# Moving a cache copy, page loads and the samples' row turning across the stages of a hybrid decoder step

### What was edited?

1. The copy of the old window rows inside HBM (4064 KB) leaves `prompt_attention`. It becomes 8 copies of 508 KB, one in each of the first 8 rounds of SP's gate loop in `rwkv`; the copy of the new rows follows the loop.
2. ACT takes the value of gate unit 5 right after the square root, and that of unit 6 between the third and the fourth exponential.
3. SP issues the first 9 pages ahead of the compression weights, and the weights as 8 pieces of 256 KB, two for each of the first four chunk states.
4. The stores of branch A and of the samples' states count on a semaphore `kept` that outlives the stage; DVE waits for it in `compress`, behind its first two sorted sequences.
5. 16 of the 64 pages of `prompt_attention` are loaded at the end of SP's list in `compress`.
6. The samples' rows are loaded at the start of `prompt_attention` and turned by PE near its end; DVE copies them behind its last tile.
7. Branch B is stored in two parts, the last one from SP and ACT, on a semaphore `ob_stored` that SP and ACT wait for in `tail`.
8. In `tail` ACT issues 4 of SP's pages for the other four samples, so SP has 20 and ACT 20.

```diff
@@ rwkv, SP @@
                     if 1 <= u < NGATE - 2:
                         sp.dma_start(wgate[:, u % 2], io["w_gates"][u % 2, u // 2 + 1]).then_inc(wgate_in[u % 2], 16)
+                    if u < NB:
+                        sp.dma_start(io["win_s"][u, 0:508], io["win_cache"][u, TS:512]).then_inc(win_dma, 16)
+                sp.dma_start(io["win_s"][:, 508:512], io["kvw"][TPR:T, :].rearrange("(b t) n -> b t n", b=NB)
+                             ).then_inc(win_dma, 16)
                 sp.wait_ge(e3_free, 1)
                 sp.dma_start(S0, io["wkv_in"]).then_inc(s0_in, 16)
                 sp.dma_start(table[:], io["page_table"]).then_inc(table_in, 16)
+                sp.wait_ge(table_in, 16)
+                sp.wait_ge(bonus_mm, 4)
+                pages_ahead(sp, 1, 0, 9, pages_in, 1)
                 sp.wait_ge(ops_ready, 1)
-                for g in (slice(0, HD), slice(HD, P)):
-                    sp.dma_start(w1[g], io["cmp_w1"][g, :, :, g]).then_inc(cw_in, 16)
+                for n in range(4):
+                    sp.wait_ge(s_out, n + 1)
+                    for g in (slice(0, HD), slice(HD, P)):
+                        sp.dma_start(w1[g, n // 2, 16 * (n % 2):16 * (n % 2) + 16], io["cmp_w1"][g, n // 2, 16 * (n % 2):16 * (n % 2) + 16, g]
+                                     ).then_inc(cw_in, 16)
...
-                sp.dma_start(io["oa_dram"][:, :, TPR:T], BD[:, :, TPR:T]).then_inc(out_dma, 16)
+                sp.dma_start(io["oa_dram"][:, :, TPR:T], BD[:, :, TPR:T]).then_inc(kept, 16)
...
-                sp.wait_ge(out_dma, 16 * 3)
+                sp.wait_ge(out_dma, 16)
@@ rwkv, ACT @@
                 A(kka[0:8, 0, 0:T], kka[0:8, 0, 0:T], ACT.Sqrt).then_inc(root_out, 1)
+                gate_value(5)
                 act.wait_ge(L_ready, 1)
...
                 A(E3[:, :, 0:T], L[:, :, 0:T], ACT.Exp, scale=-1.0).then_inc(exps, 1)
+                gate_value(6)
                 act.wait_ge(L_ready, 2)
...
-                for u in range(5, NGATE):
+                for u in range(7, NGATE):
                     gate_value(u)
...
-                    act.dma_start(io["wkv_s"][:, pr], S0[:, pr]).then_inc(states_out, 16)
-                act.wait_ge(states_out, 64)
+                    act.dma_start(io["wkv_s"][:, pr], S0[:, pr]).then_inc(kept, 16)
@@ compress, SP and DVE @@
+                load_pages(sp, table, lambda b, i: raw[b][:, bass.ds(i, 1)].rearrange("p a k t -> p (a k) t"),
+                           io["slc_pool"], 0, slc_in, (3,))
...
+                dve.wait_ge(kept, 16 * 6)
@@ prompt_attention @@
+                sp.dma_start(srow, io["q_dram"][TPR:T, :]).then_inc(rows_in, 16)
...
                 load_pages(sp, table, lambda b, i: kv[b][:, bass.ds(i, 1)].rearrange("p a k t -> p (a k) t"),
-                           io["slc_pool"], 0, ahead)
-
-                sp.dma_start(io["win_s"][:, 0:508], io["win_cache"][:, TS:512]).then_inc(stored, 16)
...
+                           io["slc_pool"], 0, ahead, range(3))
+                sp.wait_ge(ahead, 16 * (4 + 3 * NPAGES))
+                sp.wait_ge(o_out, 3)
+                for g in range(2):
+                    store_rows(sp, g, slice(0, 3 * P))
                 sp.wait_ge(o_out, 4)
...
-                sp.wait_ge(stored, 96)
-                sp.wait_ge(ahead, 16 * (4 + 4 * NPAGES))
+                store_rows(sp, 0, slice(3 * P, TPR))
...
+                def turn_samples():
+                    id32 = cst["ident"][0:TSM, 0:TSM]
+                    pe.wait_ge(rows_in, 64)
+                    pe.wait_ge(exped, N - 1)
+                    for c in range(4):
+                        X(PS[:, 32 * c:32 * c + 32], srow[:, c * P:c * P + P], id32)
+                    for br in range(2):
+                        last = X(PS[:, 128 + 32 * br:160 + 32 * br], nrow[:, br, 0:P], id32)
+                    last.then_inc(prep_mm, 1)
+
                 for k in range(N + LAG):
+                    if k == N + 1:
+                        turn_samples()
...
+                act.wait_ge(o_out, 4)
+                store_rows(act, 1, slice(3 * P, TPR))
@@ tail @@
-            sp.dma_start(qrow[:], io["q_dram"][TPR:T, :]).then_inc(rows_in, 16)
             sp.dma_start(nrow[:, 0], io["kvs"][TPR:T, :]).then_inc(rows_in, 16)
             sp.dma_start(nrow[:, 1], io["kvw"][TPR:T, :]).then_inc(rows_in, 16)
-            sp.dma_start(gate[:], io["gate_dram"][TPR:T, :]).then_inc(rows_in, 16)
+            load_pages(sp, table, page_at, io["slc_pool"], 1, pages, (3,), (0, 1))
+            sp.wait_ge(ob_stored, 128)
             load_pages(sp, table, page_at, io["slc_pool"], 1, pages, (0,))
-            load_pages(sp, table, page_at, io["slc_pool"], 1, pages, (3,), (0, 2))
...
-            pe.wait_ge(prep_out, 1)
             small(0)
...
+            load_pages(act, table, page_at, io["slc_pool"], 1, pages_act, (3,), (1, 2))
             act.wait_ge(o_mm, 1)
             act.dma_start(oT[:, 0, :, 0:TH], io["oa_dram"][:, :, 0:TH]).then_inc(o_in[0], 16)
+            act.wait_ge(ob_stored, 128)
```

More of the change, by code:

```diff
@@ L454, in gate_rows, with rwkv @@
     return io["y2_dram"].rearrange("r n -> (r n)").rearrange("(u p t) -> p u t", p=P, t=T)[:, u:u + n]
-def rwkv(nc, io, PS, sem, cst, z, hold, table, scr, ahead, low):
+def rwkv(nc, io, PS, sem, cst, z, hold, table, scr, ahead, low, kept):
     Pm = io["P"]
@@ L1311, in prompt_rows, with compress @@
             rows[:, 2048:3072].rearrange("p (b i n) -> p b i n", b=2, i=4), rows[:, 3072:4096].rearrange("p (b i n) -> p b i n", b=2, i=4))
-def compress(nc, io, PS, sem, cst, hold, table, kcT_p, vc_p, kcT_s, vc_s, raw, gate_p, ahead, qk, sorted_rows, Ec, pcT):
+def compress(nc, io, PS, sem, cst, hold, table, kcT_p, vc_p, kcT_s, vc_s, raw, gate_p, ahead, qk, sorted_rows, Ec, pcT, kept):
     with ExitStack() as ctx:
@@ L1691, in _, with prompt_attention @@
                 turned(NPAIR)
-def prompt_attention(nc, io, PS, sem, cst, vc_p, table, kv, wkv, raw, gate, qk, pT, pcT, E3):
+def prompt_attention(nc, io, PS, sem, cst, early, ob_stored, vc_p, table, kv, wkv, raw, gate, qk, pT, pcT, E3):
     with ExitStack() as ctx:
@@ L1724, in psO, with store_rows @@
             return PS[:, 3072 + 512 * (i % 2):3584 + 512 * (i % 2)]
+        def store_rows(eng, g, cols):
+            for a in range(2):
+                eng.dma_start(io["ob_dram"][half[a], 2 * g:2 * g + 2, cols], obT[half[g], a:4:2, cols]).then_inc(ob_stored, 16)
         def pT_of(i, br, g):
@@ L2102, in small @@
             def small(hf):
-                M(PS[:, GATEC[hf]:GATEC[hf] + 24], cst["rowtok"][0:TSM, hf * P:hf * P + P], gate[:], start=True, stop=True)
+                M(PS[:, GATEC[hf]:GATEC[hf] + 24], cst["rowtok"][0:TSM, hf * P:hf * P + P], gate, start=True, stop=True)
                 for b, r, q in tiles(hf):
@@ L3026, in _, with tail @@
                     dve.wait_ge(added, 2 * p + k + 1)
-def tail(nc, io, PS, sem, cst, kcT_s, vc_s, table, kv, wkv, sa, wk, x1, first, big, second, xe, slots, toks, ids, late):
+def tail(nc, io, PS, sem, cst, kcT_s, vc_s, table, kv, wkv, sa, wk, x1, first, big, second, xe, slots, toks, ids, late, ob_stored):
     w_in = [[sem(f"w_in{s}_{m}") for m in range(3)] for s in range(3)]
@@ L3041, in build, with stage @@
     with ExitStack() as ctx:
-        def stage(run, *args):
-            own = []
+        def stage(run, *args, held=()):
+            own = list(held)
             def sem(name):
@@ L3080, in build @@
                 stage(project_inputs, cst, z, scr, ahead)
-                stage(rwkv, cst, z, hold, table, scr, ahead, low)
+                stage(rwkv, cst, z, hold, table, scr, ahead, low, kept)
             more = c2.enter_context(nc.sbuf_tensor("raw", [P, NRAW - 2, NPAGES, 2, PAGE], F32))
@@ L3084, in build @@
             gate_p = c2.enter_context(nc.sbuf_tensor("gate_p", [P, 4, 3, 8], F32))
+            early = early_tiles(hold, ahead)
             kv = raw[0:4]
@@ L3091, in build @@
                 pT = rows[:, 8192:16384].rearrange("p (a g j m q) -> p a g j m q", a=2, g=2, j=4, m=4)
-                stage(compress, cst, hold, table, kcT_p, vc_p, kcT_s, vc_s, raw, gate_p, ahead, qk, rows, Ec, pcT)
-                stage(prompt_attention, cst, vc_p, table, kv, wkv, raw, gate_p, qk, pT, pcT, E3)
-            sa = sample_tiles(nc, c2, raw)
+                stage(compress, cst, hold, table, kcT_p, vc_p, kcT_s, vc_s, raw, gate_p, ahead, qk, rows, Ec, pcT, kept, held=(kept,))
+                stage(prompt_attention, cst, early, ob_stored, vc_p, table, kv, wkv, raw, gate_p, qk, pT, pcT, E3)
+            sa = sample_tiles(nc, c2, raw, early)
         wk = ctx.enter_context(nc.sbuf_tensor("wk", [P, 5, 2], F32))
@@ L3104, in build @@
         late = cst[:][:, NCST - NLATE_HELD:NCST]
-        stage(tail, cst, kcT_s, vc_s, table, kv, wkv, sa, wk, x1, first, big, second, xe, slots, toks, ids, late)
```

(1 more changed line is left out.)

75 lines of the change are left out of this document (36 added, 39 removed).

### What does the profiler show before the change?

The page is one execution under the profiler, slowest core; times in us unless marked ns, Lnnn a source line. Parts: engine busy times, 40 slices in busy tenths (PEclk is TensorE's granted clock), DMA queues, the critical chain, the costliest instruction groups (busy, mean ns, idle before and its releaser), DMA issues. The chain is left out here.

```text
span 1462.8 us, 26161 instructions
## 1 busy us (share of the span) xinstructions
PE 1224.7 (84%) x10510; PEld 751.4 (51%) x10510; DVE 507.4 (35%) x1103; ACT 270.6 (19%) x567; POOL 209.1 (14%) x239
## 2 busy tenths in 40 slices
PE   6999999798997897971588999699888888788982
PEld 5557876578996675430356855333333333233430
DVE  5232027924766566841453134212111011100113
ACT  2014013301221235640110022111011011100100
POOL 0022000200401431540201000111111111111100
PEclk9999999898999798995699999799999999989997
DMA  7242011153004762335867730699999999999995
GB/s 287 100 144 82 0 57 66 67 123 65 4 4 148 233 190 87 102 101 194 261 216 285 318 134 29 232 370 398 403 408 408 400 407 407 402 403 416 411 411 192
DMA packets 94602, 327.89 MB, mean 224 GB/s; under 512 B 25657, under 2 KB 63210, under 8 KB 80186
## 3 DMA queue, kind: packets, MB, share of 16 engines
q1 hardware_dynamic: 76170, 295.00, 53.6%
q0 software_dynamic: 10224, 22.55, 4.6%
q10 hardware_dynamic: 8096, 8.74, 1.8%
HBM read 309.45 MB, written 28.85 MB: 231 GB/s over the span
## 5 line engine op out<-in xcount | busy, mean ns | idle before, releaser
L2926 DVE TENSOR_TENSOR e_g<-e_g,PS 64x512 f32<-64x512 f32 x32 | 22.1, 690 | 305.4 <-ACT e_g L2888 305.4
L2823 PE MATMUL PS<-first,e_xs 128*64 128x512 f32 x352 | 88.7, 662 | 19.0 <-DMA first<-in_w_exp_up 18.3
L2823 PE MATMUL PS<-big,e_xs 128*64 128x512 f32 x352 | 84.6, 636 | 18.4 <-DMA big<-in_w_exp_up 17.6
L2823 PE MATMUL PS<-second,e_xs 128*64 128x512 f32 x320 | 78.6, 648 | 20.2 <-DMA second<-in_w_exp_up 20.2
L1032 PE MATMUL PS<-scr 128*128 128x272 f32 x352 | 84.3, 403 | 9.0 <-DMA scr<-in_w_gates 7.9
L2762 POOL DMA_INDIRECT xe<-scratch_h_dram,toks x32 | 30.4, 949 | 356.3 <-PE PS L2813 271.6
L1032 PEld LDWEIGHTS PS<-scr 128*128 128x128 f32 x352 | 68.6, 196 | 24.0 <-DMA scr<-in_w_gates 8.0
L318 PE MATMUL PS<-scr,p_w 128*128 128x272 f32 (+2 forms) x320 | 73.9, 393 | 0.0
L329 PE MATMUL PS<-p_w,scr 128*128 128x512 f32 (+1 forms) x192 | 71.0, 529 | 2.4 <-ACT p_ev L378 2.4
L2888 ACT ACTIVATE e_g<-PS 64x512 f32<-64x512 f32 x32 | 18.9, 591 | 286.9 <-PE PS L2823 286.9
L2823 PEld LDWEIGHTS PS<-first,e_xs 128*64 128x64 f32 x352 | 30.1, 152 | 76.4 <-issue 75.4
(11 more groups left out here) (572 smaller groups left out, 2091.9 us busy)
## 6 DMA issues: line engine op xcount, KB each, us to landing
first<-in_w_exp_gate SPq DMA_DIRECT2D x11, 2048.0 KB, 29.0
first<-in_w_exp_up SPq DMA_DIRECT2D x11, 2048.0 KB
first<-in_w_exp_down SPq DMA_DIRECT2D x11, 2048.0 KB, 24.7
big<-in_w_exp_gate SPq DMA_DIRECT2D x11, 2048.0 KB, 28.2
big<-in_w_exp_up SPq DMA_DIRECT2D x11, 2048.0 KB
big<-in_w_exp_down SPq DMA_DIRECT2D x11, 2048.0 KB, 23.9
second<-in_w_exp_up SPq DMA_DIRECT2D x10, 2048.0 KB, 33.0
second<-in_w_exp_gate SPq DMA_DIRECT2D x10, 2048.0 KB, 28.6
```

Of the source, the lines that this page charges most:

```text
L2823: last = M(ps, xs[:, b, c, :], w[s][m][:, c * DE:c * DE + DE], start=(c == 0), stop=(c == KC - 1))
L2926: V.tensor_tensor(g[:, b, :], g[:, b, :], psU, ALU.mult).then_inc(h_out, 1)
```

### What were the times without the change?

| | |
|---|---|
| median of 3 runs | 1468.82 us (1465.64 to 1472.03) |
| the profiled execution's own time | 1464.41 us |
| its span | 1462.8 us |
| PE busy | 1224.7 us (84%) |
| DVE, ACT, POOL busy | 507.4, 270.6, 209.1 us |
| DMA moved | 327.89 MB, 224 GB/s over the span |

### What was predicted before the run?

Work ahead of the expert weight stream sets its start, so savings there count fully: 34.7 + 3.95 + 7.9 + 3.1 - 1.6 - 0.4 = 47.65 us off 1464.4 gives 1416.8; plus 4.4 for a median, 1421 us, range 1411 to 1431.

### What happened to the run time?

The edit saved 3.1% of the run time.

The changed kernel takes 1423.48 us (median of 3 runs, 1421.43 to 1424.61) where the kernel before took 1468.82: a ratio of 0.9687, 95% interval 0.9659 to 0.9714. Two later pairs gave 1427.28 against 1467.50 (0.9730, 0.9711 to 0.9748) and 1426.34 against 1466.85 (0.9716, 0.9695 to 0.9737). So the gain is 40 to 45 us, about 3%. The profiled execution has an own time of 1423.48 and a span of 1421.8; against the profiled one of before (1464.41) it gains 40.9, where the sum of the prediction was 47.65.

A forecast was written before the change was run, and what follows sets the result against it.

The forecast's parts named there:

- The end of prompt attention, 34.7: Prompt attention to tail: without the cache copy and store wait, the samples' first work starts 34.7 us earlier (bounds 30.8, 35.7).
- The end of rwkv, 3.95: Change from rwkv to compress: moving the wait for the last state stores into DVE's list saves 3.95 us (bounds 0, 4.9).
- The gate loop, 7.9: Gate loop in rwkv: taking unit 5's value earlier removes PE's wait in front of unit 7, saving 7.9 us.
- 3.0 of clock left out: Gate unit 7: 3.0 us of slowness at the lower clock, not counted as gain because the clock may fall anyway.
- The weights of compress, 3.1: Scan's first chunk: loading the weights in four parts removes PE's issue wait, 3.1 us (bounds 3.1 and -9.3).
- Rival 1: Scan: the 3.1 us stay because PE stopped for another reason than full DMA; 1424 us, chance 0.10.
- The second half in the tail, -1.6: Tail: PE waits 0.6 us for POOL's pages, and last pages meeting the merge loads add 1.0; together a 1.6 us loss.
- Rival 3: Tail: the samples' second half waits for POOL's pages, so the 6.2 us of preparation are lost again; 1427 us, chance 0.09.
- Nothing waits for SP but the end of the stage: Compress: the 16 pages moved to the end of SP's list stay hidden; up to 19.4 us return if cover is short.
- Rival 2: Scan: each of the four weight parts stops PE as the halves did, 12.4 us more; 1434 us, chance 0.08.
- rival 5: Gate loop: cache pieces hold up the gate weights in SP's queue, 58 us lost together; 1479 us, chance 0.02.
- Rival 4: Ends of rwkv and prompt attention: each stage's end still holds until its stores have landed; 1429 us, chance 0.06.

The follow-up runs named there:

- stores_back: Changed kernel, but the last stores of rwkv and branch B's stores are awaited at the end of their own stages again; 1429.36 us, ratio 0.9750.
- halves: Changed kernel, but the compress weights load in two halves once the scan's operands are ready, with the nine pages behind them, as before; 1428.22 us, ratio 0.9737.
- turn_back: Changed kernel, but the samples' rows, still loaded early, are turned at the start of the tail again; 1428.78 us, ratio 0.9723.
- pages_sp: Changed kernel, but SP issues the last four of POOL's 24 pages for the samples' second half; 1427.22 us, ratio 0.9734.
- pages_split: Changed kernel, but SP issues four of POOL's pages and loads branch B's rows for unit 0 ahead of the window cache; 1422.98 us, repeated 1420.73.
- gates_back: Changed kernel, but ACT takes the values of gate units 5 and 6 behind the exponentials again; 1435.45 us, ratio 0.9767.
- control_again: The changed kernel run once more without any edit, the second of two such control runs; 1426.34 us, ratio 0.9716 (the first control: 1427.28 us, 0.9730).
- copy_back: Changed kernel, but the window cache is copied in one piece in prompt attention again and awaited at its end, no pieces in the gate loop; 1434.20 us, ratio 0.9763.

### Why was the prediction right, and where its sum was too high?

The median, 1423.48, lies 2.5 us above the forecast of 1421 and inside its range, as do the two later medians. The mechanism held: what is saved ahead of the expert stream moves it forward (725.3 and 725.8 us from unit 0 to the end). That the number came so near is partly luck. The sum was 6.6 us too high; the prediction added 4.4 us to come from the profiled execution to a median, and this time the profiled execution was the median.

- **The end of prompt attention, 34.7:** 35.6, at the upper bound. The transposes, counted at 0.95 us on the path, lie in PE's own waits but for 0.1. The stage change took 1.2 us where 1.1 was said. No run moves the 16 pages back alone; PE's wait at the end of `compress` is 1.6 us as before, so nothing waits there for them.
- **The end of rwkv, 3.95:** 5.05 to 1.42, that is 3.6; 4.0 by `stores_back`. By the ratios the stores of both stages together are worth 2.9 us, less than the 5.3 of the marks; the intervals are too wide to say that part of it is lost behind.
- **The gate loop, 7.9, and 3.0 of clock left out:** the loop won 9.1 us in the profiled execution and in the other course of the clock 6.2 (67.7 against 58.6 and 61.5; the kernel before has one profile). The ground given, that the clock may fall at the same place though PE doesn't stop, is what the traces show. Taking 7.9 was right as a middle.
- **The weights of compress, 3.1:** the cause was right, the size was not. The stall followed the load in `halves`. Of the 3.1 the first profile shows nothing (-0.2 in the scan), where 17.1 us at 1.2 GHz stood before and stand now, now with PE busy; like with like, `halves` gives 1.0 to 2.9. Rival 1 gave the time well (1424) but for a reason the run refutes, that DMA isn't the cause. The Trainium skill's page "Runtime: NRT & Kernel Launch", section "Instruction fetch mechanics", has the crossing of an instruction block mostly hidden. In the changed kernel no "issue" wait of PE in the scan is over 0.3 us, which agrees; where DMA was overfull, 2.15 and 3.1 us were not hidden, if the stall is the late fetch that `q8` points to.
- **The second half in the tail, -1.6:** -3.0. Rival 3 was the mechanism: the second half does wait for POOL's pages. The step that failed is the landing, taken as 4.2 us from a gate weight that had one other load beside it (272.73). From the last page's issue (679.9) to PE's use (687.6) it was 7.7, because everything that the end of the first half releases was loaded beside it. `turn_back` shows the consequence, the preparation's gain lost again; `pages_sp` and `pages_split` show the reason.
- **What the sum did not have:** -3.0 in `compress`, put at nothing. In the first profile SP issues the query rows 52.1 us behind the first product (518.91), against 48.9 before (527.65), PE stands 1.9 us for them, and 3.4 us at 1.2 GHz follow. "Nothing waits for SP but the end of the stage" was said of the 16 pages and is right for them; that the stage could take longer by itself was not asked. Why it does is open. An earlier start isn't shown to be the reason: in `gates_back` the stage starts at 477.30, only 1.5 us earlier than before, and takes 97.2 us. The wait for the query rows isn't all of it: `control_again` has none and takes 95.4. What the longest profiles share is more time at 1.2 GHz. All thirteen profiles with the change lie above the 91.2 of before, which is one profile.
- **Rival 2** (four stalls instead of one) and **rival 5** (pieces holding up the gate weights) did not come: the longest issue wait of PE in the scan is 0.3 us, and `copy_back` has the same gate loop without pieces. **Rival 4** is excluded by `stores_back`, which is what it described. Two of the rivals' times were added up a little high: by the prediction's own terms rival 2 is 1433.4 (1421 + 12.4) and rival 3 is 1425.6 (6.2 in place of the 1.6 already counted), which changes neither the range nor a chance.

### What carries over to other kernels?

A gain in one stage is worth its full time only up to the next wait that loads set: ask of each stage behind it what it was waiting for least narrowly, here pages in the tail. A landing time is taken from a stretch as loaded as the one it is used in, not from one with hardly anything beside it. Where DMA is full, moving an issue to another engine by itself moved only the wait (0.3 to 1.3 us), putting the bytes wanted first ahead won 2.4 to 3.4 us by itself, and both together 5.2 to 7.3, all up to unit 0. And before a stage is said to have lost or won some us, look at what it differs by between profiles of the same code.

### What did the runs show that was not expected?

One and the same code takes its stretches at 1.2 GHz in two ways in the gate loop, 3.0 us apart, and mostly makes the difference up in the scan (218.3 to 219.9 us for both, in nine profiles of ten). The clock falls there though PE hardly stops, behind or among products of 8 rows; so the wait that stood there before is not needed for it. It may be part of why undoing single parts doesn't add up: in rwkv alone 9.6, 4.0 and 2.2 us come back one by one (each against the mean of those nine profiles, 218.8, or the control beside it), and 12.5 for all together.

The stall without a releaser has a trace of its own: in both kernels that have it PE stops at the same product, behind a transfer on the instruction queue that begins 0.1 to 1.1 us behind the group's start, where in the changed kernel it begins 2.8 us ahead.
